# Clearing the attention square on another engine, one more wait for Pool, and a new written order of score, level and turning steps in a hybrid decoder layer

## What was changed

Four edits, one of them large:

- DVE no longer clears ATT, and no longer waits for `s_m` there. Pool clears it after masking the gate, and waits for the first key sums before that. The first level copy on DVE waits for Pool's clearing (`s_gate` at 2).
- Pool waits for the end of q's rotation (`s_qrot`) before `x_lo(3)`.
- `PLAN` is written anew from `state_end` to `i5`: `cmp_turn` comes ahead of `u0`; `z_turn` ahead of `u1`; level 0 comes ahead of `u2` where it came behind it; the score, mask and level steps are spread otherwise over the turning steps. From `m2` on the order is the old one.
- A semaphore is renamed.

```diff
-    s_gate = sem("branch_gates_masked")
+    s_gate = sem("branch_gates_masked_then_gla_att_cleared")
...
-    PLAN = """s0 x0 e0 s1 x1 e1 gla_v s2 x2 e2 s3 x3 e3 i0 hidden level_q state cmp_out state_end u0 cmp_turn u1 z_turn
-        s4 u2 l0 x4 v0 u3 v1 x5 u4 s5 v2 x6 s6 e4 e5 v3 l1 x7 u5 s7 e6 v4 l2 u6 e7 s8 i1 x8 u7 i2 v5 l3 s9
-        s10 v6 x9 u8 v7 u9 e8 s11 x10 l4 v8 u10 l5 v9 x11 l6 e9 e10 u11 v10 e11 l7 i3 u12 u13 gla_out s12
-        x12 x13 e12 s13 v11 gla_gate u14 x14 e13 u15 x15 s14 v12 s15 gla_turn v13 u16 e14 v14 v15 u17 m0
-        m1 u18 e15 v16 i4 i5 u19 v17 m2 u20 v18 m3 u21 v19 m4 u22 v20 m5 u23 v21 m6 u24 v22 m7 u25 v23 m8
-        u26 v24 m9 u27 v25"""
+    PLAN = """s0 x0 e0 s1 x1 e1 gla_v s2 x2 e2 s3 x3 e3 i0 hidden level_q state cmp_out state_end cmp_turn u0 z_turn u1
+        x4 s4 l0 v0 u2 x5 e4 s5 u3 l1 e5 v1 s6 x6 u4 s7 v2 v3 e6 l2 x7 u5 s8 e7 v4 i1 l3 u6 i2 u7 v5 s9 x8
+        l4 u8 e8 x9 u9 v6 s10 l5 v7 u10 s11 v8 x10 l6 v9 x11 e9 u11 s12 l7 i3 v10 x12 e10 e11 u12 u13
+        gla_out x13 s13 u14 e12 v11 gla_gate s14 u15 e13 x14 v12 v13 s15 x15 gla_turn u16 u17 v14 v15 m0
+        e14 v16 m1 e15 u18 i4 u19 i5 v17 m2 u20 v18 m3 u21 v19 m4 u22 v20 m5 u23 v21 m6 u24 v22 m7 u25 v23
+        m8 u26 v24 m9 u27 v25"""
...
+        pool.wait_ge(s_m, 1)
+        pool.memset(ATT[:], 0.0).then_inc(s_gate, 1)
         for t in POOL_X:
+            pool.wait_ge(s_qrot, 1)
             x_lo(t)
...
-        dve.wait_ge(s_m, 1)
-        dve.memset(ATT[:], 0.0)
         level_distances(4, NLEV).then_inc(s_lvd, 1)
...
             if lev:
                 dve.wait_ge(s_cp, lev)
             else:
+                dve.wait_ge(s_gate, 2)
                 dve.wait_ge(s_gm, 16)
```

## The program it belongs to

```
proj = rms_norm(h) @ w_in                 # q, k, v, decay, gates for both groups
o_gla = chunked gated linear attention(q, k, v, log_decay)      # per head, causal, decaying state
o_nsa = g0*attend(q, compressed k, v) + g1*attend(q, selected k, v) + g2*attend(q, window k, v)
mixed = concat(rms_norm(o_gla)*silu(z1), o_nsa*silu(z2)) @ w_out
h = h + rms_norm(mixed)
h = h + rms_norm((p @ w_ple) * sigmoid(h @ w_gate))
```

## Baseline

| | us |
|---|---|
| median of 3 runs (lowest to highest) | 248.86 (248.64 to 250.01) |
| the profiled execution | 249.91 |
| its span, core 1, the slowest (fastest: core 6) | 248.1 (244.3) |
| around the span | 1.81 |
| TensorE busy on core 1 | 235.3, 95% of the span |
| DVE, ACT, Pool busy on core 1 | 165.3, 156.1, 90.2 |

### Its profile

One profiled execution on the slowest core, in us unless ns is written; L12 is line 12 of the kernel. 1 busy time (PEld: TensorE's weight loads), 2 busy tenths in 40 slices (PEclk: granted clock), 3 DMA queues, 4 the chain that ended last, 5 costly groups with the idle time before them and its releaser, 6 DMA issues.

```text
span 248.1 us, 3783 instructions; the slowest of 8 cores (244.3 to 248.1 us)
## 1 busy us (share of the span) xinstructions
PE 235.3 (95%) x1395; PEld 199.5 (80%) x1395; DVE 165.3 (67%) x326; ACT 156.1 (63%) x278; POOL 90.2 (36%) x87
## 2 busy tenths in 40 slices
PE   8999999999999999999979999998998999999990
PEld 6888889699988788888969988996986976654790
DVE  2445503467991998839999876577988785567343
ACT  4376557956459786544877679324958785882431
POOL 1448602495200000000051006799080958860300
PEclk9999999999999999999999999999999999999997
DMA  6899899996008337364968923079993599200002
GB/s 156 242 317 281 246 293 318 259 274 209 0 13 235 110 95 191 112 165 160 275 228 233 332 116 85 1 153 278 219 241 152 155 285 306 102 1 0 3 0 85
DMA packets 17655, 42.95 MB, mean 173 GB/s; under 512 B 1970, under 2 KB 6884, under 8 KB 17508
## 3 DMA queue, kind: packets, MB, share of 16 engines
q1 hardware_dynamic: 17492, 42.70, 59.8%
q10 hardware_dynamic: 144, 0.00, 0.0%
HBM read 42.17 MB, written 0.52 MB: 172 GB/s over the span
## 4 chain that ended last, share of the span: by engine, by line
PE 53%; DMA 19%; issue 8%; DVE 6%; ACT 5%; SPq 3%; POOL 2%; DVEq 0%; POOLq 0%; ACTq 0%
DMA w_slc_raw<-in_w_slc 5%; PE psum L697 5%; PE psum L699 5%; PE psum L698 5%; PE psum L1067 4%; DMA x_rows<-in_x_tok 4%; DMA w_gla_win_raw<-in_w_gla_win 4%; DMA x_raw<-in_xT 3%; PE psum L1097 3%; PE psum L958 3%; DMA gla_q_dec<-in_zeros 3%; PE psum L852 2%; PE psum L854 2%; PE psum L853 2%; POOL w_gate_lo L1588 2%
## 5 line engine op out<-in xcount | busy, mean ns | idle before, releaser
L1424 ACT ACTIVATE pT_hi<-psum 128x512 fp32r<-128x512 f32 (+1 forms) x28 | 16.5, 595 | 15.2 <-PE psum L1067 15.1
L2001 DVE TENSOR_TENSOR pT_lo<-psum,pT_hi 128x512 fp32r<-128x512 f32 (+1 forms) x28 | 19.2, 689 | 10.1 <-ACT pT_hi L1424 9.8
L697 PE MATMUL psum<-w_gla_win_hi,xT_hi 128*128 128x512 f32 (+1 forms) x64 | 22.4, 351 | 0.0
L698 PE MATMUL psum<-w_gla_win_lo,xT_hi 128*128 128x512 f32 (+1 forms) x64 | 22.4, 350 | 0.0
L699 PE MATMUL psum<-w_gla_win_hi,xT_lo 128*128 128x512 f32 (+1 forms) x64 | 22.4, 350 | 0.0
L1530 POOL TENSOR_TENSOR gates<-gates,consts 128x8 f32<-128x8 f32 x1 | 0.2, 208 | 56.8 <-ACT gates L1282 56.8
L1773 DVE TENSOR_TENSOR w_own_lo<-w_own,w_own_hi 128x792 fp32r<-128x792 f32 (+1 forms) x16 | 17.1, 1098 | 2.5 <-ACT w_own_hi L1277 2.5
L1277 ACT ACTIVATE w_own_hi<-w_own 128x792 fp32r<-128x792 f32 (+1 forms) x16 | 14.8, 958 | 3.9 <-DMA w_own<-in_w_own 3.8
L1553 POOL TENSOR_TENSOR p_slc<-p_slc,gate_over_sum 128x512 f32<-128x512 f32 x16 | 17.0, 1094 | 0.2
L909 PE MATMUL psum<-gla_k_dec_hi,x_tok_hi 128*128 128x256 f32 x56 | 16.3, 290 | 0.2 <-DVE x_tok_lo L1768 0.2
L911 PE MATMUL psum<-gla_k_dec_hi,x_tok_lo 128*128 128x256 f32 x56 | 15.8, 283 | 0.0
(11 more groups left out here) (308 smaller groups left out, 749.5 us busy)
## 6 DMA issues: line engine op xcount, KB each, us to landing
x_rows<-in_x_tok SPq DMA_DIRECT2D x8, 512.0 KB, 9.1
w_own<-in_w_own SPq DMA_DIRECT2D x8, 512.0 KB, 5.3
w_out<-in_w_out SPq DMA_DIRECT2D x8, 512.0 KB, 8.2
w_gate<-in_ple_gate SPq DMA_DIRECT2D x8, 512.0 KB, 11.2
x_tok<-in_x_tok SPq DMA_DIRECT2D x7, 512.0 KB, 5.8
w_own<-in_w_own SPq DMA_DIRECT2D x8, 396.0 KB, 4.1
x_raw<-in_xT SPq DMA_DIRECT2D x6, 512.0 KB, 7.6
w_gla_win_raw<-in_w_gla_win SPq DMA_DIRECT2D x8, 256.0 KB, 6.5
```

The costliest lines, as they stand in the source:

```text
L697: pe.matmul(out, XTh[:, k, ts], wh[:, k, 0:hi], start=first, stop=False)
L698: pe.matmul(out, XTh[:, k, ts], wl[:, k, 0:hi], start=False, stop=False)
L1424: act.activation(PTh[0:w, u % PRING], bank(4 + u % 2)[0:w], ACT.Copy).then_inc(s_phi, 1)
L2001: dve.tensor_tensor(PTl[0:w, u % PRING], bank(4 + u % 2)[0:w], PTh[0:w, u % PRING].bitcast(F32), ALU.subtract).then_inc(s_plo, 1)
```

## Forecast, written ahead of the run

TensorE, busy 95% of the slowest core's span, was the bound. Cores that lost the race gain 1.7 + 0.2 + 0.9 = 2.8 us, others 0.9; with core 2 then slowest, 1.4 less: 247.5 (247.0 to 248.0; overall range 246.0 to 249.0).

## Timing with the edit

Change in run time: -1.0%.

The changed kernel took 246.85 us (median of five, 246.13 to 247.40) beside 248.86 of the kernel before (five, 248.49 to 251.07), 2.0 us less by the medians (0.8%). The ratio by the means is 0.9896, with a 95% interval of 0.9847 to 0.9945. Timed again on another chip the ratio was 0.9917 (0.9872 to 0.9962). The forecast was 247.5, 1.4 us less; the sign was right, the places in the main, and the size came out 0.6 larger. (In some executions the cores of one die run some 15 us longer at a granted clock of about 0.88, with either kernel; the comparisons leave these out.)

A forecast was written before the change was run, and what follows sets the result against it.

The forecast's parts named there:

- The race: At q's rotation, Pool's block 3 starting first holds DVE's last step 2.50 us, not 0.28; TensorE waits 1.7 on losing cores.
- The dead heat: Ahead of Pool's block 3: rotation ends at 126.16, ACT's high part at 126.13, so the wait holds Pool by nothing that counts.
- at the same time: Pool's block 3 ends at about 128.7, just when key sums 3 on TensorE want it.
- So of the 1.9 only 0.5 counts: Key sums: losing cores gain 1.7 + 0.2, but core 2, which gains neither, becomes the slowest, 0.5 behind core 1.
- Rival 1: The slowest core lost the race and the others lie far behind, so all 2.8 us count: 246.1; chance 0.18.
- I count nothing: Clearing moved to Pool: the 0.2 us wait at key sums 2 goes on core 1; nothing gained on core 2.
- The order's sum, -0.9: New order up to the output projection: +0.35 for `u2`, -1.25 from levels' waits; bounds +0.35 to -1.4.
- levels' waits: Behind level 0, weight loads waiting for DVE's copies give back 0.62 to 1.4 us; 1.25 taken.
- as early as the zeros allow, in both orders: Level 0: TensorE arrives about 0.75 us earlier but only waits longer for the zeros; `u2` still to do, +0.35.
- 2 (the order gives nothing): Zeros hold level 0 and the levels' wait returns elsewhere; only the 0.5 is left: 248.4; chance 0.22.
- rival 3: Pool's next subtraction holds DVE's low part of block 4; key sums 4 wait 0.5 us: 248.0; chance 0.07.
- Rival 4: ACT becomes the pace at `i1` and `i3`, delaying level copies on DVE; some 2.3 us lost, 250.7; chance 0.08.

The follow-up runs named there:

- f5_no_wait: The changed kernel without Pool's wait for q's rotation; ratio to the kernel before 0.9920 (0.9881 to 0.9960).
- e3_order: The kernel before with the new `PLAN` only, clearing and Pool's order as before; ratio to the kernel before 0.9968 (0.9937 to 0.9999).
- e2_clear: The kernel before with the clearing of ATT moved from DVE to Pool, without Pool's wait; ratio to the kernel before 0.9944 (0.9912 to 0.9977).
- e1_wait: The kernel before with only Pool's wait for q's rotation added; ratio to the kernel before 0.9957 (0.9923 to 0.9991).
- f1_u2: The changed kernel with `u2` ahead of level 0 again; ratio to the kernel before 0.9929 (0.9899 to 0.9959).
- f3_zeros_u2: The changed kernel with the zeros fetched earlier in smaller pieces and `u2` ahead of level 0; ratio to the kernel before 0.9911 (0.9884 to 0.9938).
- g1_after: The changed kernel itself, timed again on another chip beside the kernel before; ratio 0.9917 (0.9872 to 0.9962).
- f4_clear3: The kernel before with the clearing of ATT done three times on DVE; ratio to the kernel before 1.0299 (1.0247 to 1.0350).

## Afterwards

### Why the prediction was right, and where it missed

**The race** was read rightly, and the wait or the clearing by itself ends it: 0.28 us on all cores, nothing at L928, and no edit but one that moves the rotation or Pool changes it. The Trainium skill, "SBUF — State Buffer", section "Who interferes with whom", states that a DVE instruction with two SBUF inputs contends with a GpSimd one that reads SBUF, and that the order of issue decides which of the two is blocked. The traces agree, with DVE's 2.39, 2.32 and 1.98 us above, each of which ended only after a subtraction of Pool that had started first.

**The dead heat** between rotation and ACT (126.16 and 126.13 in the prediction) came out as 124.02 and 124.06 on core 1, so the wait holds Pool by little, some 0.07 us (f5_no_wait). The second one, key sums 3 wanting block 3 "at the same time" as Pool has it, Pool lost by some 0.2 us: the weight load's 0.22 to 0.25 us behind Pool are one of the signs that the prediction had named against itself, small as it is. The clearing, 0.5 us by estimate, took 0.52.

**"So of the 1.9 only 0.5 counts"** is the term that was mis-sized. The clearing and the wait by themselves took 1.6 ± 0.5 off the slowest core. The prediction took the order of arrival of one execution as given, in which core 2, a winner, lay 0.5 behind core 1. But the start of the key sums moves by up to 4 us between cores and executions, so the slowest core is another one each time, and a core that lost, as three of eight did in the profiles of the kernel before and of e3_order, can be it. (Of the executions that weren't profiled it isn't known which cores lost.) Rival 1's 1.9 was the other end; the truth lies nearer to it.

That the clearing is worth nothing on the winners ("I count nothing") missed by some 0.2 us. Two winners that didn't wait at key sums 0 or 1, core 6 before and core 7 of e3_order, take 34.10 and 34.09 us from key sums 0 to `hidden`; the four such cores of e2_clear take 33.85 to 33.94. The mean of the cores of e2_clear lies 0.41 below that of e1_wait, with errors of the same size, so the rest stays open.

**The order's sum, -0.9,** came out, but its terms didn't. From `hidden` to `m0` the mean fell from 47.80 to 46.79 us, by 1.01 (46.89 in e3_order, whose spans fell by 0.9 ± 0.5 and, in the mean of the cores, 1.11 ± 0.31). The prediction had all of it behind level 0: the stretch from there to `m0` was to shrink by about 0.9. It shrank by 0.60 to 0.63 on the six cores that took the zeros as they landed. With `u2` inside costing 0.44 on such cores (f1_u2), near the +0.35, the "levels' waits" gave back 1.04 and not 1.25. That `u2` costs nothing where the zeros are early held too: there, between levels 0 and 1, it covers DVE's copy, and ahead of level 0 it brings back a wait of 0.50 (f3_zeros_u2).

What made up for it is level 0 itself. It was to start "as early as the zeros allow, in both orders"; in the mean it starts 0.35 earlier, counted from `hidden`. The landing doesn't follow the order: SP issues the first zeros 7.34 us behind `hidden` on every core of both kernels, and the last ones land 16.1 to 18.1 us behind it before (mean 17.23), and 16.7 to 17.4 after (17.01). Over five profiles with the old order and four with the new one the means agree, at 17.0. But in the old order TensorE came to level 0 at 17.13 at the earliest, and on cores 0 and 6 the zeros were there sooner. Core 6 before: the last zeros are issued at 159.51 and land some 6.7 us later, at 166.2, and level 0 starts at 167.25:

```profile
L662 SPq DMA_DIRECT2D gla_q_dec<-in_zeros x2: 661/666/670, 158.2 to 159.5; - x2
DMA to landing us min/median/max: 5.7/6.2/6.7
```

```profile
167.25 0.62 PE L1021 MATMUL psum<-gla_q_levels,gla_k_levels 128*128 128x128 f32 x4
```

In the new order TensorE is there at about 16.4 (core 7 of g1_after, without a wait), and takes such zeros as they come. So by estimate 0.13 of the 0.35 is the order's, on cores 0 and 6, and 0.22 the chance of two executions. On core 1 that chance even made the wait shorter, 0.42 us and not above 0.6 as forecast: its last zeros landed 16.7 us behind `hidden` instead of 17.7. `z_turn` waits 0.3, not 0.45.

**`hidden`** kept the time, as predicted: no wait there. **Rivals:** 2 (the order gives nothing) is refuted by e3_order. The collision of rival 3 did move: on core 1 block 5's low part takes 1.98 us where it took 1.23. No wait of TensorE for it followed. Rival 4 isn't seen: no level waits, and `i1` and `i3` leave no trace on TensorE.

### What to carry to other kernels

A 0.1 us race between two engines shows as the same instruction at two lengths (0.28 and 2.50) on different cores; look for that, and give the side that matters room, as its price grows in steps (f4_clear3). Where cores arrive at different times by chance, price an edit by its mean over cores and executions, and don't let one execution's order decide what counts. Before taking a step that stands ahead of a wait as paid or free, see how early what is waited for can be there, and what the step covers behind it. Cut a timeline where both orders have the same work on either side, and look at the waits of the weight loads beside those of the matmuls.

### What was not expected of the hardware

After TensorE had stood for 3.59 us, its granted clock was 0.50 and then 0.74 in the two stretches of 2 us shown, which cost about 1.5 us; after 1.69 us at the same place it was 1.00. And the landing of the zeros, issued 7.34 us behind `hidden` on every core, spread over 16.1 to 18.1 us behind it before and made the cores differ: from `hidden` to level 0 they are up to 0.69 us apart in the changed kernel (16.95 to 17.64), and 0.02 (16.36 to 16.38) where the zeros come earlier.
